# The first 128 columns of an output projection's weights as a DMA of their own

## What was changed

For an output projection the DMA of the first ring slot is issued as two: columns 0 to 127 of all k-tiles (512 B runs, 0.5 MB) with a semaphore `w_early`, then columns 128 to 511 (1536 B runs, 1.5 MB) with the semaphore of before. ScalarE's split of panel 0 waits for `w_early` alone, and that of every other panel for the slot's own semaphore. TensorE's own wait for a tile is kept only for units that read the ring itself and dropped for those that read split panels, which is every unit of these projections. The second slot and all other uses of `gemm` load as before.

```diff
--- before.py
+++ after.py
@@ -142,19 +142,23 @@
     return E
 
 
-def ring_of(E, c, name, ws, slots=2, at_once=True):
+def ring_of(E, c, name, ws, slots=2, at_once=True, early=0):
 
 
     G = Parts()
     width = max(w.shape[1] * w.shape[2] for w in ws)
-    G.base = 0
+    G.base, G.early = 0, E.sem(f"{name}_w_early") if early else None
     G.slots, G.ring = slots, c.enter_context(E.nc.sbuf_tensor(f"{name}_ring", [P, slots, width], FP))
     G.loaded = [E.sem(f"{name}_w_loaded{i}") for i in range(slots)]
     G.tile = lambda j, w: G.ring[:, j % slots, 0:w.shape[1] * w.shape[2]].rearrange("p (k n) -> p k n", k=w.shape[1])
 
     def fetch(sp):
+
         for j, w in enumerate(ws[0:slots]):
-            sp.dma_start(G.tile(j, w), w).then_inc(G.loaded[j], 16)
+            at = early if j == 0 else 0
+            if at:
+                sp.dma_start(G.tile(j, w)[:, :, 0:at], w[:, :, 0:at]).then_inc(G.early, 16)
+            sp.dma_start(G.tile(j, w)[:, :, at:], w[:, :, at:]).then_inc(G.loaded[j], 16)
     G.fetch = fetch
     if at_once:
         with E.nc.Block() as block:
@@ -244,7 +248,7 @@
             last.then_inc(self.x_low, 1)
 
 
-def gemm(E, name, jobs, banks=8, split=None, ahead=None, normed=None, squares=None, then_fetch=None, then=None):
+def gemm(E, name, jobs, banks=8, split=None, ahead=None, normed=None, squares=None, then_fetch=None, then=None, early=0):
 
 
 
@@ -275,7 +279,7 @@
         panels[-1] = (j, part[0], u + 1, part[3])
         panel_of.append(len(panels) - 1)
     with ExitStack() as c:
-        G = ahead or ring_of(E, c, name, [job["w"] for job in jobs])
+        G = ahead or ring_of(E, c, name, [job["w"] for job in jobs], early=early)
         slots, loaded = G.slots, G.loaded
         fr = lambda n, shape: c.enter_context(nc.sbuf_tensor(f"{name}_{n}", shape, mybir.dt.float32r))
         if normed:
@@ -327,7 +331,7 @@
             for u, (j, (mms, _, _, part)) in enumerate(units):
                 if u < start:
                     continue
-                if j != before:
+                if j != before and panel_of[u] is None:
                     pe.wait_ge(loaded[j % slots], G.base + 16 * (j // slots + 1))
                 before = j
                 if u >= banks:
@@ -362,7 +366,10 @@
             j, n0, _, m = panels[p]
             w, high, low = tile(j)[:, :, n0:n0 + m], wh[:, p % parts, :, 0:m], wl[:, p % parts, :, 0:m]
             if me == "act":
-                eng.wait_ge(loaded[j % slots], G.base + 16 * (j // slots + 1))
+                if G.early and n0 + m <= early and j == 0:
+                    eng.wait_ge(G.early, 16)
+                else:
+                    eng.wait_ge(loaded[j % slots], G.base + 16 * (j // slots + 1))
                 if p >= parts:
                     eng.wait_ge(full, panels[p - parts][2])
                 eng.activation(high, w, ACT.Copy).then_inc(w_high, 1)
@@ -704,7 +711,7 @@
     gemm(E, name, [dict(w=kn(w[:, g * 512:(g + 1) * 512]),
                         units=[feature_unit(E, x, n * P, P, a, b, "dve", ev(4 * g + n, s, a, b))
                                for n in range(4) for s, (a, b) in enumerate(segs)]) for g in range(2)],
-         split=(x, KT, T), squares=squares, then_fetch=then_fetch, then=then)
+         split=(x, KT, T), squares=squares, then_fetch=then_fetch, then=then, early=P)
 
 
 def dilated(E, qT, kT, V, H, stream):
```

## The program it belongs to

```python
# 1: attention and HGRN mixer of the first block
mixed = jnp.concatenate([y_attn, y_hgrn], axis=-1)
x = x + mixed @ w_out[layer]                       # (512,1024) @ (1024,1024)
# ... mixture of experts ...
# 2: layer 0 of the second block, 512 latent and 256 context rows
return jnp.concatenate([att, gla.reshape(B, L, GLA_HEADS * GLA_DV)], axis=-1) @ w_out
h_lat = h_lat + ml[2] * o_lat                      # h_ctx likewise
# 3: layer 1, 512 latent rows
return o.reshape(B, L, GDN_WIDTH) @ w_out
h_lat = h_lat + ml[2] * o_lat
```

## Where the time went without the edit

| | |
|---|---|
| time, median of 3 | 3284.04 us (3277.59 to 4704.25) |
| profiled execution | 3268.36 us, span 3266.6 us |
| TensorE busy | 2874.7 us (88%), weight loads 2133.8 us (65%) |
| VectorE busy | 1146.1 us (35%) |
| ScalarE busy | 908.9 us (28%) |
| GpSimd busy | 261.6 us (8%) |
| DMA | 389.77 MB, mean 119 GB/s |
| granted TensorE clock | 0.941 of full speed |

### Its profile

The page is one execution under the profiler, slowest core; times in us unless marked ns, Lnnn a source line. Parts: engine busy times, 40 slices in busy tenths (PEclk is TensorE's granted clock), DMA queues, the critical chain, the costliest instruction groups (busy, mean ns, idle before and its releaser), DMA issues. The chain is left out here.

```text
span 3266.6 us, 53253 instructions
## 1 busy us (share of the span) xinstructions
PE 2874.7 (88%) x23046; PEld 2133.8 (65%) x23046; DVE 1146.1 (35%) x1729; ACT 908.9 (28%) x1483; POOL 261.6 (8%) x215
## 2 busy tenths in 40 slices
PE   5988766999999699899899999998895777599999
PEld 4654445444544376566678888887683677478887
DVE  2123323222222311735444233234242444443433
ACT  3223311111111412424433112123233444332222
POOL 0011000000000000210010000001001545110001
PEclk9999787999999899979999999999896999799999
DMA  3239641999998021000201211111210000212321
GB/s 119 78 143 350 233 156 39 385 396 389 395 390 319 34 78 44 13 22 1 75 29 52 65 64 64 64 64 39 94 39 7 4 5 4 105 59 97 97 96 64
DMA packets 216297, 389.77 MB, mean 119 GB/s; under 512 B 8251, under 2 KB 89302, under 8 KB 215606
## 3 DMA queue, kind: packets, MB, share of 16 engines
q1 hardware_dynamic: 133430, 185.82, 16.5%
q10 hardware_dynamic: 82688, 201.33, 16.1%
HBM read 381.36 MB, written 5.77 MB: 119 GB/s over the span
## 5 line engine op out<-in xcount | busy, mean ns | idle before, releaser
L1698 PE MATMUL ps<-mlp_h_low,mlp_w_high 128*128 128x512 f32 (+1 forms) x768 | 272.0, 354 | 0.0
L1698 PE MATMUL ps<-mlp_h_high,mlp_w_high 128*128 128x512 f32 (+1 forms) x768 | 271.9, 354 | 0.0
L1698 PE MATMUL ps<-mlp_h_high,mlp_w_low 128*128 128x512 f32 (+1 forms) x768 | 271.6, 354 | 0.0
L1594 ACT ACTIVATE mlp_w_high<-mlp_ring 128x2048 fp32r<-128x2048 f32 x64 | 122.2, 1912 | 316.2 <-PE ps L1698 316.2
L1698 PE MATMUL ps<-mlp_x_low,mlp_w_high 128*128 128x512 f32 (+1 forms) x576 | 204.0, 354 | 0.0
L1698 PE MATMUL ps<-mlp_x_high,mlp_w_high 128*128 128x512 f32 (+1 forms) x576 | 203.9, 354 | 0.0
L1698 PE MATMUL ps<-mlp_x_high,mlp_w_low 128*128 128x512 f32 (+1 forms) x576 | 203.7, 354 | 0.0
L1598 DVE TENSOR_TENSOR mlp_w_low<-mlp_ring,mlp_w_high 128x2048 fp32r<-128x2048 f32 x64 | 146.5, 2292 | 62.5 <-ACT mlp_w_high L1594 62.5
L314 PE MATMUL ps<-proj_x_high,proj_w_high 128*128 128x512 f32 (+3 forms) x384 | 141.2, 368 | 27.8 <-DVE proj_x_low L357 27.8
L1698 PEld LDWEIGHTS ps<-mlp_h_high,mlp_w_high 128*128 128x128 f32 x768 | 145.3, 189 | 20.4
L1698 PEld LDWEIGHTS ps<-mlp_h_low,mlp_w_high 128*128 128x128 f32 x768 | 145.3, 189 | 20.0
(11 more groups left out here) (513 smaller groups left out, 5886.5 us busy)
## 6 DMA issues: line engine op xcount, KB each, us to landing
e_wg<-in_w_gate_dram ACTq DMA_DIRECT2D x16, 4096.0 KB, 14.9
e_wu<-in_w_up_dram ACTq DMA_DIRECT2D x16, 4096.0 KB, 14.5
e_wd<-in_w_down_dram ACTq DMA_DIRECT2D x16, 4096.0 KB, 13.8
mlp_ring<-in_mlp_w_dram SPq DMA_DIRECT2D x64, 1024.0 KB, 5.0
ada_ring<-in_ada_w_dram SPq DMA_DIRECT2D x24, 2048.0 KB, 9.1
proj_ring<-in_w_in_dram SPq DMA_DIRECT2D x7, 2048.0 KB, 7.5
conv_ring<-in_gdn_w_in_dram SPq DMA_DIRECT2D x8, 1024.0 KB, 5.1
proj_ring<-in_even_w_in_dram SPq DMA_DIRECT2D x3, 2048.0 KB, 7.6
```

The costliest lines, as they stand in the source:

```text
L1594: act.activation(self.high[:, slot], self.ring[:, slot], ACT.Copy).then_inc(self.w_high, 1)
L1698: last = pe.matmul(bank(st, n, s, b - a), w[:, st % 2, k, n * P:(n + 1) * P], x[:, k, a:b], start=(k == 0 and p == 0), stop=(k == KT - 1 a ...
```

## Expected

The prediction took ScalarE's wait for the weights' landing to hold up each output projection's head: 7.6 - 4.4 = 3.2 us saved each, 9.6 us in all off 3284.04 us, giving 3274 us, range 3263 to 3284.

## On the chip

Run time stayed within half a per cent, down by 0.34%.

The changed kernel takes 3261.09 us (median of 16 runs, 3253.73 to 3273.64), the kernel before in the same series 3272.80 us. The ratio is 0.9966, with a 95% interval of 0.9953 to 0.9979: faster by 11.1 us, between 6.9 and 15.4. The kernel before had been measured at 3284.04 us by its first three runs; that median was high. One run of before, 4704.25 us, was disturbed and is left out of the ratio. The profiled execution of the changed kernel took 3266.03 us (span 3264.2 us).

The account below looks back on a forecast made before the run.

Parts of the forecast that it names:

- the base: Time of the kernel before, 3284.04 us, from which the forecast gain of 9.6 us was taken to reach 3274 us.
- the same sum: Base time minus 9.6 us, which is 3.2 us (7.6 - 4.4) at each of the three output projections.
- the landing of the piece: Head of each output projection: the first 0.5 MB lands 4.0 to 5.0 us after issue, most likely 4.4, against 7.6.
- which wait ends last: Head of each output projection: ScalarE waits for the weights, idle 10.06, 8.73 and 20.87 us; data come last, not the engine.
- nothing gives it back: Panel 1's wait for the rest, 8 to 8.5 us after issue, ends before ScalarE finishes its splits at about 9.7 us.
- The case that the prediction held against itself: Output projections: piece lands at about 7 us, rest some 3 us later; some 2 us lost in each, 3290 us.
- the slow start moves with the first matmul: TensorE begins each projection slowly either way (0.77 us for the first matmul); that start moves with the landing.
- the shift reaches the end: After the three heads: the saving, 3.2 us a projection and 9.6 us in all, shifts all that follows.

## Review

### Why the prediction was wrong about the time, and right about the mechanism

**The cause of the gain.** The kernel became 11.1 us faster (ratio 0.9966, 0.9953 to 0.9979) because the first weight split of each of the three output projections (ScalarE rounds the first 128 columns to their high part, and all else at the head follows it) starts when 0.5 MB has landed instead of 2 MB: 3.96 us after the issue instead of 7.66 at the first of them. TensorE's idle time ahead of the three first matmuls fell by 11.0 us, from 40.8 to 29.8. With the weights still sent in two pieces and TensorE's own wait for the whole tile still dropped, but the split waiting for both pieces, the ratio was 1.0010 (0.9993 to 1.0027) and the idle time 42.4 us: the early wait is the cause, and without it neither time nor trace shows a gain from the divided DMA or from TensorE's dropped wait.

**Where it failed: the base.** The prediction subtracted 9.6 us from 3284.04 us, the median of three runs of which one stood at 4704.25 us, so that it was simply the higher of the two that remained. It came to 3274 us with 3263 as the lower bound; measured were 3261.09. The kernel before has a median of 3272.80 us in the longer series of 16 and of 3274.26 us over 34 runs on another occasion, with single runs from 3262.63 to 3287.06. So 11.2 of the 13 us by which the forecast was off are the base, and the base was off by as much as the whole gain. The profiled execution, at 3268.36 us, already pointed below it. With the base of the longer series the same sum gives 3263.2 us, 2.1 us from the measured time. With hindsight, the three ordinary numbers (3284.04, 3277.59, 3268.36) average to 3276.7 us; the same sum gives 3267 us from there, and a range of 10 us to each side holds the result.

**A term too large: the landing of the piece.** The prediction drew a line through two loads (1 MB in 5.0 us, 2 MB in 7.5) to 3.75 us for 0.5 MB, and then added to it for the short runs of 512 B, to 4.4 us. No row stood behind the addition. Measured were 3.7 to 3.9 us; the line was right and the addition was not needed. The first splits started 0.4 to 0.7 us earlier after the issue than forecast. From issue to first split the three projections took 22.98 us before and 11.62 after, 11.4 us less where 9.6 had been forecast, beside 11.0 us of TensorE's idle time. With this and the longer series' base the sum is 3261.4 us. A piece of 1 MB in runs of 1 KB allowed the first split 5.02 us after the issue, on the same line. The Trainium skill, "DMA: Bandwidth & Descriptors", section "Specifications", puts the smallest transfer that runs at line rate at 512 B or more; the piece's runs are just of that size, and the trace agrees: 3.7 to 3.9 us where the line of the loads with longer runs gives 3.75.

**Right: which wait ends last.** That the weights' landing, and no engine, holds up the head was right. ScalarE had been idle for 10.06, 8.73 and 20.87 us when the first tile landed, and nothing took the place of that wait when it became shorter. The first matmul stayed 3.06 us behind the first split at the first projection.

**Right: nothing gives it back.** The next 128 columns (panel 1) need the rest of the tile, which landed at about 404.5 us, and ScalarE asked for it at 405.71 us, after the split of the activation x. The margin is 1.2 us there, and 1.9 and 1.2 us at the other two projections. From the first issue to the split of panel 2, which waits for TensorE's first work, the three heads together took 11.2 us less. The case that the prediction held against itself, a slow piece and a late rest that cost 2 us a projection, did not come: with the split made to wait for both pieces it started 0.3, 0.4 and 1.2 us later after the issue than with one load (7.97 against 7.66 us at the first), and the three cost 1.6 us of TensorE's idle time.

**Right: the slow start moves with the first matmul.** TensorE's granted clock was 0.50 (the lower of its levels, 1.2 GHz) while it waited at the first head, and stayed there after the first matmul: from 406.6 to 409.5 us before and from 403.7 to 407.0 us after; it was 1.00 (2.4 GHz) from 410.5 and from 408.5 us on. From the first matmul to the split of panel 2 the three heads together took 26.2 us before and 26.4 after. The shorter wait neither saved this start nor made it dearer.

**Right: the shift reaches the end.** With the first split made to wait for a second tile too, TensorE's idle time at the heads rose by 15.5 us and the time by 15.7 us (9.5 to 21.6; ratio 1.0048, 1.0029 to 1.0066). With an early piece of 1 MB in place of 0.5 MB both stood between: against the kernel before the idle time fell by 8.3 us and the time by 9.2 us (3.3 to 15.1). Most of a shift at the heads arrives at the end; to a microsecond the times don't show it.

**A part that was not priced.** The diff also drops TensorE's own wait for the whole tile. With that wait put back, the first matmul started 8.07 us after the issue instead of 7.02, and TensorE idled 2.5 us more over the three heads; the ratio was 0.9971 (0.9956 to 0.9987). The forecast took this wait as gone and gave it no price. By the traces it holds 2.5 of the 11.0 us; the times alone do not separate the two kernels.

**What the profiled pair would have told alone.** The two profiled spans differ by 2.4 us (3266.6 and 3264.2). The changed kernel was 5.6 us ahead where the scan of layer 1 begins, and lost 8.5 us in it at a granted clock of 0.90 (from 2500 to 2800 us) against 0.94 of the other execution. Kernels that did other things at the heads spent 276.4 to 281.1 us there too, one of them the kernel before with a longer wait (278.2 us). The mean clock is not all of it: with a piece of 256 columns the scan took 281.0 us at 0.93. That the clock and the scan's length vary from one execution to the next is seen; what sets either was not tried.

### What to carry to other kernels

Where an engine waits at the head of a stage for a tile of which the first step uses a quarter, and nothing else ends later there, send that quarter first with a semaphore of its own, and see that every reader (here TensorE too) waits only for what it reads: the gain is the difference of the two landings, once for each stage. Check that the work on the piece covers the landing of the rest. When the expected gain is a few tenths of a per cent, forecast the difference and take the base from all ordinary times, the profiled one included; one median of three can be off by as much as the gain.

### What the runs showed of the hardware that was not expected

- Loads issued by SyncE landed after 3.7 to 4.1 us for 0.5 MB (nine loads in three kernels, other loads issued behind them), and medians of larger ones after 5.0 us for 1 MB and 7.5 us for 2 MB: about 2.5 us and 2.5 us per MB, with runs of 512 B on the same line as those of 2 KB. Another group of 2 MB loads, issued from 219 to 367 us where the DMA engines were 94% busy, has a median of 9.1 us. The Trainium skill, "DMA: Bandwidth & Descriptors", section "Anatomy of one DMA — SWDGE (gpsimd) path", fits a DMA issued by GpSimd with 2.0 us plus the bytes over 436 GB/s; as an estimate that is 3.2 us for 0.5 MB and 6.8 us for 2 MB. That fit is of another issuing path; for these loads the measured times, 0.5 to 0.9 us longer, decide.
- Executions of one and the same program differ by 24 us (3262.63 to 3287.06 over 34 runs), twice the effect studied, and the longer ones show the lower granted clock: the eight runs with 0.936 or 0.937 took 3276.60 to 3287.06 us, the seven with 0.943 to 0.945 took 3262.86 to 3271.70 us. In the six profiled kernels one stage of many small matmuls took 272.2 to 281.1 us with a granted clock of 0.92 to 0.96 over the stage, and the two don't go together throughout: 280.7 us at 0.92, 281.0 at 0.95, 272.2 at 0.96.
